# Expert numbers of a top-k routing put together on GpSimd instead of VectorE

### Which function is being tuned?

```python
v1, i1 = lax.top_k(s1, P_TOPK)
v2, i2 = lax.top_k(s2, P_TOPK)
cand = (v1[..., :, None] + v2[..., None, :]).reshape(blk, P_HEADS, P_TOPK * P_TOPK)
vals, ci = lax.top_k(cand, P_TOPK)
expert = (jnp.take_along_axis(i1, ci // P_TOPK, axis=-1) * P_NKEYS
          + jnp.take_along_axis(i2, ci % P_TOPK, axis=-1))
gate = jax.nn.softmax(vals, axis=-1)
u = u_tab[expert]
v = v_tab[expert]
act = jax.nn.gelu(jnp.einsum('nd,nhkd->nhk', x, u).astype(jnp.float32), approximate=False)
return jnp.einsum('nhk,nhkd->nd', (gate * act).astype(v.dtype), v)
```

### What was edited?

VectorE keeps the search for the best 16 and the comparison that makes the one-hot array. The multiply, the sum (now a tree of four additions of halves, each in place), the joining of the two positions and the write to `idx` are done by GpSimd in a new function `place`, as a chain in which each instruction waits for the one before. Pass 0 is placed ahead of the first gather on GpSimd's queue, the others as side work at beats after VectorE's part. The wait on `placed` ahead of the gathers goes, as GpSimd itself writes `idx`; VectorE waits on `placed` before it overwrites the positions in the next pass.

```diff
+        self.pooled = Chain(None, st.sem("r_pooled"))
...
-    def rank(self, dve, r, n, col, scored, sc, chunk):
+    def rank(self, dve, r, n, scored, sc, chunk):
...
         yield from self.top16(dve, sc, v, ix, 2 * n, chunk)
+        if r:
+            dve.wait_ge(self.placed, r)
         self.step(dve, dve.tensor_copy(self.ixf[:, 0:2 * n], ix[:, 0:2 * n]))
...
         for s in range(2):
             yield
-            self.step(dve, dve.tensor_tensor(hot[:, s, 0:n], self.halff[:, s, 0:n, :, None].to_broadcast(full),
-                                             self.iota[:, None, None, :].to_broadcast(full), ALU.is_equal))
-            self.step(dve, dve.tensor_tensor(hot[:, s, 0:n], hot[:, s, 0:n],
-                                             iv[:, :, s, None, :].to_broadcast(full), ALU.mult))
-            yield
-            self.step(dve, dve.tensor_reduce(part[:, s, 0:n], hot[:, s, 0:n], AX.X, ALU.add))
-        self.step(dve, dve.scalar_tensor_tensor(out=part[:, 0, 0:n], in0=part[:, 0, 0:n], scalar=float(PK),
-                                                in1=part[:, 1, 0:n], op0=ALU.mult, op1=ALU.add))
-        dve.tensor_copy(self.S.idx[:, col:col + n * PTOP].rearrange("p (h k) -> p h k", h=n), part[:, 0, 0:n]
-                        ).then_inc(self.placed, 1)
+            dve.tensor_tensor(self.hot[:, s, 0:n], self.halff[:, s, 0:n, :, None].to_broadcast(full),
+                              self.iota[:, None, None, :].to_broadcast(full), ALU.is_equal).then_inc(self.halved, 1)
...
-        yield from at(max(b, beat + self.late(n, chunk) + 1))
+        yield from at(beat + self.late(n, chunk) + 1)
         self.gates(dve, r, n, col)
...
+    def place(self, pool, at, beat, r, n, col, chunk):
+        beat += self.late(n, chunk)
+        yield from at(beat)
+        self.pooled.engine = pool
+        step, hot, part = self.pooled, self.hot, self.part
+        iv = self.ixf[:, 0:2 * n].rearrange("p (h s) k -> p h s k", s=2)
+        for s in range(2):
+            pool.wait_ge(self.halved, 2 * r + s + 1)
+            step(pool.tensor_tensor(hot[:, s, 0:n], hot[:, s, 0:n],
+                                    iv[:, :, s, None, :].to_broadcast([P, n, PTOP, PTOP]), ALU.mult))
+            yield from at(beat + 1 + 2 * s)
+            for k in (8, 4, 2):
+                step(pool.tensor_tensor(hot[:, s, 0:n, :, 0:k], hot[:, s, 0:n, :, 0:k], hot[:, s, 0:n, :, k:2 * k],
+                                        ALU.add))
+            step(pool.tensor_tensor(part[:, s, 0:n], hot[:, s, 0:n, :, 0], hot[:, s, 0:n, :, 1], ALU.add))
+            yield from at(beat + 2 + 2 * s)
+        step(pool.tensor_scalar(part[:, 0, 0:n], part[:, 0, 0:n], float(PK), None, ALU.mult))
+        step(pool.tensor_tensor(part[:, 0, 0:n], part[:, 0, 0:n], part[:, 1, 0:n], ALU.add))
+        step(pool.tensor_copy(self.S.idx[:, col:col + n * PTOP].rearrange("p (h k) -> p h k", h=n), part[:, 0, 0:n]))
+        pool.nop().then_inc(self.placed, 1)
...
     def pool(self, pool, at):
-        yield from self.cached.pool(pool, at)
+        yield from together(self.first.side_pool(pool, at), self.cached.pool(pool, at))
+        for t, (_, second) in enumerate(self.beats):
+            yield from self.route.pool(pool, at, second, t)
         yield from self.decode.pool(pool, at)
...
                 def load_u(i):
...
-                    if col % (4 * PTOP) == 0:
-                        pool.wait_ge(work.ranks.placed, LAYER0_RANKS * layer + col // (4 * PTOP) + 1)
                     if i >= RU:
                         pool.wait_ge(dotted, i - RU + 1)
...
+                work.first.pool(pool)
                 pool.wait_ge(work.first.summed, 6)
                 for i in range(NU + LAG):
```

More of the change, by code:

```diff
@@ L1843, in __init__ @@
         self.iota = S.M.c("iota16")
-        self.sc_copied, self.ranked, self.shifted, self.expd, self.placed = (
-            st.sem("r_" + n) for n in ("sc_copied", "ranked", "shifted", "expd", "placed"))
+        self.sc_copied, self.ranked, self.shifted, self.expd, self.halved, self.placed = (
+            st.sem("r_" + n) for n in ("sc_copied", "ranked", "shifted", "expd", "halved", "placed"))
         self.vec = [st.sem("r_vec"), 0]
+        self.pooled = Chain(None, st.sem("r_pooled"))
     def step(self, dve, ins):
@@ L1891, in rank @@
         self.step(dve, dve.tensor_copy(self.halff[:, :, 0:n], self.half[:, :, 0:n]))
-        hot, part = self.hot, self.part
-        iv = self.ixf[:, 0:2 * n].rearrange("p (h s) k -> p h s k", s=2)
         for s in range(2):
             yield
-            self.step(dve, dve.tensor_tensor(hot[:, s, 0:n], self.halff[:, s, 0:n, :, None].to_broadcast(full),
-                                             self.iota[:, None, None, :].to_broadcast(full), ALU.is_equal))
-            self.step(dve, dve.tensor_tensor(hot[:, s, 0:n], hot[:, s, 0:n],
-                                             iv[:, :, s, None, :].to_broadcast(full), ALU.mult))
-            yield
-            self.step(dve, dve.tensor_reduce(part[:, s, 0:n], hot[:, s, 0:n], AX.X, ALU.add))
-        self.step(dve, dve.scalar_tensor_tensor(out=part[:, 0, 0:n], in0=part[:, 0, 0:n], scalar=float(PK),
-                                                in1=part[:, 1, 0:n], op0=ALU.mult, op1=ALU.add))
-        dve.tensor_copy(self.S.idx[:, col:col + n * PTOP].rearrange("p (h k) -> p h k", h=n), part[:, 0, 0:n]
-                        ).then_inc(self.placed, 1)
+            dve.tensor_tensor(self.hot[:, s, 0:n], self.halff[:, s, 0:n, :, None].to_broadcast(full),
+                              self.iota[:, None, None, :].to_broadcast(full), ALU.is_equal).then_inc(self.halved, 1)
     def late(self, n, chunk):
@@ L1926, in dve @@
         b = beat
-        for _ in self.rank(dve, r, n, col, scored, sc, chunk):
+        for _ in self.rank(dve, r, n, scored, sc, chunk):
             b += 1
             yield from at(b)
-        yield from at(max(b, beat + self.late(n, chunk) + 1))
+        yield from at(beat + self.late(n, chunk) + 1)
         self.gates(dve, r, n, col)
@@ L2055, in dve, with pool @@
             yield from self.ranks.dve(dve, at, first, r, 4, 2 * NJ + 1 + NJ * t + 2 * m + 2, col, self.ranks.sc, chunk)
-        S.leave(dve, self.ranks.placed, LAYER0_RANKS + 2 * t + 2)
+    def pool(self, pool, at, beat, t):
+        for first, r, col, chunk in self.passes(beat, t):
+            yield from self.ranks.place(pool, at, first, r, 4, col, chunk)
+        self.S.leave(pool, self.ranks.placed, LAYER0_RANKS + 2 * t + 2)
     def sync(self, sp, t):
@@ L2167, in pool @@
             load(p)
+        yield from self.ranks.place(pool, at, self.RANK_D, 9, 2, SEQ, 4)
     def blocks_pe(self, pe, at):
@@ L2633, with now @@
 LAYER0_RANKS = 5
+def now(beat):
+    return ()
 class FirstRoute:
@@ L2908, in dve @@
         S.norm_scale(dve, step, 0, 0, self.gain)
-        for k, _ in enumerate(self.ranks.rank(dve, 0, 4, COL0[0], 2, self.sc[0], 4)):
+        for k, _ in enumerate(self.ranks.rank(dve, 0, 4, 2, self.sc[0], 4)):
             if k == self.MIDDLE:
@@ L2932, in softmaxes, with pool, side_pool @@
             yield from self.ranks.act(act, at, self.beat(r), r, n, 2)
+    def pool(self, pool):
+        for _ in self.ranks.place(pool, now, 0, 0, 4, COL0[0], 2):
+            pass
+    def side_pool(self, pool, at):
+        for r, n, col in self.PASSES[1:]:
+            yield from self.ranks.place(pool, at, self.beat(r), r, n, col, 2)
 class SideWork:
```

### Where does the old version spend its time?

How to read it: one execution, slowest core, us unless ns; L and a number is a source line. 1 busy time by engine, 2 the same in 40 slices (tenths; PEclk the granted TensorE clock), 3 DMA queues, 4 the chain that set the end, 5 groups by cost and what they waited for, 6 DMA issues and landing times. The chain is left out here.

```text
span 2491.9 us, 22609 instructions
## 1 busy us (share of the span) xinstructions
PE 1946.2 (78%) x6982; PEld 966.0 (39%) x6982; DVE 1485.1 (60%) x3338; ACT 717.4 (29%) x1732; POOL 1445.0 (58%) x1285
## 2 busy tenths in 40 slices
PE   5989798699878576888868878965768877759766
PEld 4435467344434232555522344452223333313311
DVE  1025357688465553476686456759447777764753
ACT  1111112477656311241112124311123333302111
POOL 2021006667877775568577576754557666456674
PEclk9985699799989888788899878988888999869879
DMA  6232508999999999989999998997889999999897
GB/s 201 102 118 97 186 10 289 376 346 345 363 410 412 396 402 392 350 296 400 362 407 402 386 403 325 343 402 281 286 320 406 363 366 368 359 326 402 292 366 278
DMA packets 253936, 805.63 MB, mean 323 GB/s; under 512 B 41780, under 2 KB 46392, under 8 KB 244344
## 3 DMA queue, kind: packets, MB, share of 16 engines
q0 software_dynamic: 176496, 673.82, 70.8%
q1 hardware_dynamic: 77176, 130.37, 14.7%
q10 hardware_dynamic: 144, 0.00, 0.0%
HBM read 798.37 MB, written 14.04 MB: 326 GB/s over the span
## 5 line engine op out<-in xcount | busy, mean ns | idle before, releaser
L3204 PE MATMUL g_acc<-g_vrow,g_diag 128*128 128x512 f32 (+1 forms) x1524 | 811.7, 669 | 249.8 <-DMA g_vrow<-in_peer_v_dram,f_idx 141.0
L3058 POOL DMA_INDIRECT f_u<-in_peer_u_dram,f_idx x576 | 650.2, 1129 | 471.4 <-DVE g_dot L3145 173.7
L3074 POOL DMA_INDIRECT g_vrow<-in_peer_v_dram,f_idx x576 | 679.5, 1180 | 342.1 <-issue 144.1
L3145 DVE CUSTOM_DVE_ANT_0 f_u<-f_u,f_h 128x1024 f32<-128x1024 f32 x576 | 692.8, 1220 | 202.6 <-DMA f_u<-in_peer_u_dram,f_idx 157.8
L3204 PEld LDWEIGHTS g_acc<-g_vrow,g_diag 128*128 128x128 f32 (+1 forms) x1524 | 279.0, 197 | 698.5 <-issue 527.8
L3118 DVE SCALAR_TENSOR_TENSOR x<-g_vrow,g_w,x 128x1024 f32<-128x1024 f32 x195 | 249.7, 1281 | 98.5 <-DMA g_vrow<-in_peer_v_dram,f_idx 90.4
L3170 ACT ACTIVATE g_diag<-const,g_w 128x128 f32<-128x128 f32 (+1 forms) x381 | 131.9, 379 | 188.0 <-DVE g_w L3101 182.1
L1240 PE MATMUL g_side<-g_slab 128*128 128x512 f32 (+3 forms) x288 | 123.7, 568 | 47.9 <-DMA g_slab<-in_nsa_w_in_dram 47.4
L1100 PE MATMUL g_side<-g_slab 128*128 128x512 f32 x256 | 135.7, 613 | 4.4 <-ACT g_slab L1138 2.5
L2221 PE MATMUL g_side<-g_cmp_kT,g_q_blk 128*32 128x512 f32 x160 | 88.0, 634 | 42.1 <-DVE g_cmp_kT L2352 28.1
L1138 ACT ACTIVATE g_slab<-g_side 64x256 f32<-64x256 f32 x256 | 96.7, 378 | 63.1 <-PE g_side L1089 59.9
(11 more groups left out here) (407 smaller groups left out, 2404.4 us busy)
## 6 DMA issues: line engine op xcount, KB each, us to landing
g_slab<-in_nsa_w_in_dram SPq DMA_DIRECT2D x15, 2048.0 KB, 18.9
g_slab<-in_peer_w_q_dram SPq DMA_DIRECT2D x14, 2048.0 KB, 20.0
mp_w<-in_mlstm_w_in_dram SPq DMA_DIRECT2D x6, 2048.0 KB, 9.9
g_slab<-in_nsa_w_out_dram SPq DMA_DIRECT2D x6, 2048.0 KB, 12.2
f_u<-in_peer_u_dram,f_idx POOLq DMA_INDIRECT x576, 8.2
g_vrow<-in_peer_v_dram,f_idx POOLq DMA_INDIRECT x576, 7.9
g_slab<-in_state_win_kv_dram SPq DMA_DIRECT2D x8, 1024.0 KB, 10.2
out_win_s_dram<-in_state_win_kv_dram SPq DMA_DIRECT2D x1, 8128.0 KB
```

The costliest lines, as they stand in the source:

```text
L3058: pool.indirect_dma_start(u[:, i % RU, :], None, u_table, bass.IndirectOffsetOnAxis(ap=idx[:, col:col + 1], axis=0), element_offset=layer ...
L3074: pool.indirect_dma_start(vrow[:, i % RV, :], None, v_table, bass.IndirectOffsetOnAxis(ap=idx[:, col:col + 1], axis=0), element_offset=lay ...
L3145: dve.tensor_tensor_reduce(row, row, h[:, t, :], 1.0, 0.0, ALU.mult, ALU.add, dot[:, g % 2, k:k + 1]).then_inc(dotted, 1)
L3204: mm = pe.matmul(acc[0:n, a, :], diag[:, q % (2 * GRP), 0:n], vrow[:, i % RV, a * 512:a * 512 + 512], start=first and on_pe[i] == on_pe[GR ...
```

### What were the times without the change?

| | |
|---|---|
| time, median of 3 runs | 2493.67 us (2485.83 to 2503.95) |
| the profiled execution's own time | 2493.67 us |
| its span in the profile | 2491.9 us |
| TensorE busy | 1946.2 us (78%) |
| VectorE busy | 1485.1 us (60%) |
| GpSimd busy | 1445.0 us (58%) |
| ScalarE busy | 717.4 us (29%) |
| granted TensorE clock, mean | 0.874 of full speed |
| moved by DMA | 805.63 MB, mean 323 GB/s |

### Faster or slower?

Change in run time: +3.4%.

The kernel with the change took 2585.11 us (median of 4 runs, 2579.38 to 2597.84) against 2497.08 us for the kernel before (median of 4, 2485.83 to 2503.95). The ratio is 1.0342, with a 95% interval of 1.0303 to 1.0383: slower by 3.4%, 88 us. In what follows, before and after stand for the kernel without and with the change. The profiled execution of after has a span of 2568.0 us, 76 us more than that of before.

What follows compares the result with a forecast made beforehand. Only the first pass was certainly on the path; in the other nine neither side was clearly the limit. 5.5 us lost + 12 for delayed gathers - 20 gained, about -2 us, gave 2492 us, no change, range 2462 to 2522.

Steps and rivals of the forecast that it cites:

- 12 us more come in two or three slots, and the nine rows of each ring should cover most of it: GpSimd's queue, passes after the first: 12 us of placing per full pass, mostly hidden by gathered rows already in the rings.
- 12 us for delayed gathers: Nine passes after the first: gathers held back by GpSimd's placing were set to cost 12 us in all.
- The gain of 20 us from VectorE: Nine passes after the first: VectorE sheds 5 us a pass, only partly worth anything, set at 20 us gained.
- the 49 us forecast: Ten ranking passes: work taken off VectorE, 5.3 us per full pass, about 49 us of its 1485 us.
- The first pass: Before the first gather, on the path for certain: GpSimd should end near 374.5 instead of 369.0 us, 5.5 us lost.
- 110 us forecast for all ten passes: GpSimd's new placing work: 12 us a full pass with waits, 110 us in all.
- The strongest way to the other side: GpSimd's pieces hold back gathers while DMA engines limit: 4 us on nine passes, about 2535 us; slower by over 1%: 0.26.

Runs made afterwards that it cites:

- the run with tiny operations: Kernel before, VectorE placing all passes; GpSimd at the beats of passes 1 to 9 runs chains of 128x16 operations, result unused: 2574.22 us, ratio 1.0292.

### Why was the prediction wrong?

The main cause: GpSimd issues all gathers, and in five of the ten places where the change puts its new work (the placing of the expert numbers) GpSimd's queue has next to no waits for other engines that this work could fill (0.3 us in 69, 5.7 in 95 and 0.6 in 58). With GpSimd placing only those five passes (3, 4, 5, 6 and 9), 61 us of operations, the kernel took 2573.48 us, 75 us more than the kernel before in the same session (2498.19 us); with only the other five, 63 us of operations, it took 2509.07 us, 11 us more. The kernel before with GpSimd merely kept busy for 133 us at the beats of passes 1 to 9, with nothing moved and no wait of VectorE, ScalarE or TensorE for it, took 2574.22 us, 76 us more.

- **"12 us more come in two or three slots, and the nine rows of each ring should cover most of it": this step failed.** It set GpSimd's 2.9 us of issues a slot against the mean slot of some 3.7 us, and so saw slack in every slot. The slots are not alike. The window of 460 to 600 us, from which it judged the first passes, holds 35 us of GpSimd's waits for other engines, and all of them end before 576 us, where pass 3 came to stand. At slots 48 to 72 of the kernel before a slot took (644.51 - 576.08) / 24 = 2.85 us and GpSimd waited for no other engine (0.3 us in 69 us); at slots 24 to 48 it took 4.40 us and GpSimd waited 35 us. The reading that fits: a ring of nine rows hides a delay once, but it must be filled again, and a queue with no spare time can't fill it. In the stretch of passes 3 and 4 (576 to 670 us) the DMA engines' share fell from 0.94 to 0.83 and what they moved from 364 to 301 GB/s, and it isn't made up: slots 72 to 252, with no pass in them, run at the same pace in both kernels (after minus before is +27.1 us at their start and +21.5 us at their end).
- **The size: 12 us for delayed gathers.** Five passes cost 75 us, about 15 us each, for 61 us of operations on GpSimd. There, a microsecond of work on GpSimd cost a microsecond of the kernel and more.
- **The gain of 20 us from VectorE was not there.** The five passes with slack take some 26 us (5 x 5.3, an estimate from the first pass) off VectorE, and with them alone moved the kernel was not faster but 11 us slower. With VectorE keeping all its work and GpSimd merely kept busy the loss was 76 us, no more than the change's 88. What set the pace there in place of VectorE was not separated. VectorE also got back only 25 of the 49 us forecast: its dot products alone went from 692.8 to 708.8 us.
- **The first pass was sized right and did not count.** Forecast 5.5 us, measured 6.0 at the first gather and 5.9 at the first dot product; by slot 12 it is gone.
- **The operations on GpSimd were sized a little too low:** 110 us forecast for all ten passes, waits in the chain included; the sum of their durations alone is 107 us in passes 1 to 9 and 12 us in pass 0. That is not where 88 us come from.
- **The strongest way to the other side, that the work on GpSimd holds back the gathers, was named right, but sized too small.** It put 4 us on each of nine passes, which gave 2535 us; in truth the passes in full stretches take 15 us and the others about 2.
- **The waits that the trace shows first are not the cause.** VectorE's waits of 21.2, 17.7 and 11.3 us on GpSimd look like 50 of the 76 us. With VectorE's waits on GpSimd cut from 51.3 to 5.1 us in all (and one of 12.5 us new on ScalarE) the kernel still took 2572.83 us, and VectorE's waits for u rows rose from 223.1 to 251.2 us; with the handshake through GpSimd kept and the work taken off it the kernel took 2497.08 us, as before. The waits are where GpSimd's lateness came out.

What stays open: in the full stretches of the kernel before the DMA engines are busy too (share 0.94 at 576 to 670 us, 1.03 at 1280 to 1400 us). GpSimd's 42 issues at 576 to 645 us kept it busy 56.5 us, 1.35 us each, where its shortest take 0.94. Whether GpSimd's issues or the DMA engines set the pace there before the change was not separated; with the work on GpSimd the DMA engines do less. TensorE's mean granted clock fell in the stretch of passes 3 and 4 as well, from 0.96 to 0.85 of full speed, but TensorE was busy 65.8 of 94 us there, against 83.2 before; whether the lower clock adds to the loss was not separated. Nor was the rest between the 76 us lost with GpSimd merely kept busy and the 88 us of the change, two numbers from loads that differ (133 us with its gaps, against 119 us of operations).

### What carries over to other kernels?

Before work is moved to an engine that issues the DMAs, read its waits by stretch, not its mean busy share: 58% of the span hid stretches in which GpSimd waited 0.3 us in 69. Here 61 us of work put in such stretches cost 75 us; 63 us where GpSimd had waits to fill, the first pass among them, cost 11 us. When a new wait shows in the trace after, take it away and leave the work, or keep it and leave the work out, before believing that it is the cause.

### What did the runs show of the hardware?

Operations of GpSimd and VectorE lengthened each other. In VectorE's timeline of after the product of 128x4 elements took 1.22 us, where its median is 0.158 us; GpSimd's multiply ran from 2405.26 to 2406.71 us beside it, and the product ended at 2406.73:

```profile
2405.51 1.22 DVE L3133 TENSOR_TENSOR g_w<-g_gelu,f_gate 128x4 f32<-128x4 f32 x1
```

The other way, GpSimd's last addition of each half of a full pass (128x64) took between 0.29 and 1.32 us. The Trainium skill, "SBUF — State Buffer", section "Who interferes with whom", says that a `tensor_tensor` of VectorE with both inputs in SBUF contends with GpSimd's reads, that the shared ports are an exclusive lock, and that the order of issue decides who blocks. The trace agrees for this pair (GpSimd's started first, and both end within 0.02 us). That this is not the main cost is seen in the run with tiny operations: they were lengthened too (436 ns on average, 252 ns at least), but the product of 128x4 elements took 0.225 us at most, and VectorE's busy time there was 1486.1 us, as before (1485.1), while the kernel lost 76 us.
